# One-hot products for the first two and the last two experts of a streaming encoder step

**Trace summary.** How to read it: one execution, slowest core, us unless ns; L and a number is a source line. 1 busy time by engine, 2 the same in 40 slices (tenths; PEclk the granted TensorE clock), 3 DMA queues, 4 the chain that set the end, 5 groups by cost and what they waited for, 6 DMA issues and landing times.

```text
span 876.6 us, 11529 instructions
## 1 busy us (share of the span) xinstructions
PE 747.5 (85%) x4650; PEld 443.4 (51%) x4650; DVE 191.1 (22%) x482; ACT 116.8 (13%) x279; POOL 123.5 (14%) x220
## 2 busy tenths in 40 slices
PE   5999999999999999979999988777887888878840
PEld 3676665556746656534555454444453544545420
DVE  2002433245331534211111111011011110101114
ACT  3101311023221422000000000000000000000001
POOL 2110000100010001421221211111121121211123
PEclk9999999999999998879999999999999999999985
DMA  8955962420277236399999999999999999999924
GB/s 257 377 217 223 317 211 96 169 83 1 96 261 275 96 120 250 109 382 385 404 413 410 407 415 406 402 404 403 410 413 414 419 415 420 419 414 419 372 82 138
DMA packets 71607, 261.40 MB, mean 298 GB/s; under 512 B 14055, under 2 KB 30463, under 8 KB 62960
## 3 DMA queue, kind: packets, MB, share of 16 engines
q1 hardware_dynamic: 62192, 244.54, 71.7%
q0 software_dynamic: 8192, 16.27, 5.4%
q10 hardware_dynamic: 1184, 0.04, 0.1%
HBM read 249.37 MB, written 24.97 MB: 313 GB/s over the span
## 4 chain that ended last, share of the span: by engine, by line
PE 51%; DMA 36%; SPq 5%; DVE 3%; issue 2%; POOL 2%; ACT 1%; ACTq 0%; POOLq 0%; DVEq 0%
PE pA L1079 12%; DMA ring<-in_w_exp_gate 11%; PE pA L1493 10%; DMA ring<-in_w_exp_up 9%; PE pA L1085 7%; DMA ahead<-in_w_exp_gate 7%; SPq L542 5%; DMA ahead<-in_w_exp_up 5%; PE pS L1514 3%; PE pA L1102 3%; DMA ring<-in_w_in 1%; DMA zone<-hn_d,idx_cur 1%; PE pTr L1480 1%; PE pS L1168 1%; PE pA L1112 1%
## 5 line engine op out<-in xcount | busy, mean ns | idle before, releaser
L1493 PE MATMUL pA<-ring,zone 128*64 128x256 f32 x1536 | 180.6, 389 | 29.0 <-DMA ring<-in_w_exp_up 24.7
L1493 PEld LDWEIGHTS pA<-ring,zone 128*64 128x64 f32 x1536 | 113.7, 140 | 97.1 <-DMA ring<-in_w_exp_up 38.8
L1514 PE MATMUL pS<-ring,zone 128*64 128x512 f32 x384 | 87.7, 598 | 18.6 <-DVE zone L1901 15.5
L1079 PE MATMUL pA<-hT,ring 128*128 128x320 f32 x320 | 88.1, 434 | 1.6 <-DVE hT L1588 1.2
L1890 DVE TENSOR_TENSOR zone<-zone,pA 128x256 f32<-128x256 f32 x32 | 13.5, 422 | 306.2 <-ACT zone L992 306.2
L1493 PE MATMUL pA<-ahead,zone 128*64 128x256 f32 x512 | 66.1, 416 | 13.0 <-DMA ahead<-in_w_exp_up 11.7
L1079 PEld LDWEIGHTS pA<-hT,ring 128*128 128x128 f32 x320 | 60.0, 190 | 26.0 <-DVE hT L1588 1.4
L1493 PEld LDWEIGHTS pA<-ahead,zone 128*64 128x64 f32 x512 | 40.6, 150 | 38.8 <-DMA ahead<-in_w_exp_up 16.9
L1514 PEld LDWEIGHTS pS<-ring,zone 128*64 128x64 f32 x384 | 27.4, 136 | 63.5 <-issue 42.5
L999 ACT ACTIVATE zone<-pS 128x512 f32<-128x512 f32 x32 | 19.1, 597 | 302.2 <-PE pS L1514 302.2
L722 POOL COPY idx_cur<-srow 64x1 uint32 (+1 forms) x32 | 5.7, 179 | 317.8 <-PE pTr L1480 312.2
(11 more groups left out here) (272 smaller groups left out, 698.2 us busy)
## 6 DMA issues: line engine op xcount, KB each, us to landing
ring<-in_w_exp_gate SPq DMA_DIRECT2D x24, 2048.0 KB, 31.4
ring<-in_w_exp_up SPq DMA_DIRECT2D x24, 2048.0 KB, 36.4
ring<-in_w_exp_down SPq DMA_DIRECT2D x24, 2048.0 KB, 35.3
ahead<-in_w_exp_gate SPq DMA_DIRECT2D x8, 2048.0 KB, 31.3
ahead<-in_w_exp_up SPq DMA_DIRECT2D x8, 2048.0 KB, 37.4
ahead<-in_w_exp_down SPq DMA_DIRECT2D x8, 2048.0 KB, 35.1
ring<-in_w_in SPq DMA_DIRECT2D x6, 2048.0 KB, 13.8
y_d<-zeros SPq DMA_DIRECT2D x1, 8192.0 KB, 43.2
```

What stands on the lines that cost most here:

```text
L1079: last = mm(bank[:, 0:n], w[:, c, m * P:(m + 1) * P], xT[:, c, 0:n], start=c == 0, stop=c == C - 1)
L1493: last = mm(pA[b][half * SLOTS:(half + 1) * SLOTS, x * HF:(x + 1) * HF], xeT[:, b, c, :], w[:, c, half * HF:(half + 1) * HF], start=c == 0 ...
L1514: last = mm(pS[b][half * SLOTS:(half + 1) * SLOTS, 0:512], aT[:, b, f % 2, (f // 2) * SLOTS:(f // 2 + 1) * SLOTS], w[:, f, half * 512:(hal ...
```

**Old kernel.**

| | before |
|---|---|
| median of 3 timed runs | 880.99 us (880.88 to 913.42) |
| the profiled execution, its own time | 878.33 us |
| its span | 876.6 us, 11529 instructions |
| PE / PEld / DVE / ACT / POOL busy | 85% / 51% / 22% / 13% / 14% |
| moved | 261.40 MB, mean 298 GB/s |

**Task.**

```
def hier_moe(h, ...):                       # h = rmsnorm(x, g_ffn), 320 tokens
    l1 = x @ w_r1 + b_r1;  grp = argmax(l1)               # one of 4 groups
    l2 = x @ w_r2 + b_r2;  top 2 of the group's 8 experts  # gate: 320 x 32, two entries a row
    for e in range(32):
        a = silu(x @ w_g[e]) * (x @ w_u[e])
        y = y + gate[:, e:e+1] * (a @ w_d[e])
    return y
x = x + hier_moe(rmsnorm(x, g_ffn), ...)
out = rmsnorm(x, g_final)
```

**Modification.** Four things, by what they do:

1. **Output of cross-attention.** The sample tile's two column halves are computed side by side in the two halves of one bank (`out_sample`, one place `("co", 2, 0)` instead of two). PE turns `xres` itself (`transpose_result`) and not the scaled `hn`; the reciprocal root enters afterwards, in the router's logits and in `in_place`. `hn` is still made and stored.
2. **Counting.** `pos` is written with 6 products and not 9.
3. **Experts 0 and 1.** `list`, its indices, the two gathers and six `keep_warm` products go. PE multiplies `in_place` by `xres` (`pick_rows`, six products of 512 columns, into `pS[1]`), ACT and DVE copy a half each to `picked`, PE turns it (8 transposes), and DVE makes both experts' `xeT` in two instructions (`picked_in`). POOL clears the gather buffer.
4. **Experts 30 and 31.** Their rows are neither stored nor gathered. DVE makes one-hot matrices with the gates in them (`last_lists`, `last_one_hot`), PE turns them beside expert 1 (`turn_last`), DVE keeps the result (`last_kept`). At the end `last_rows(e, t)` multiplies them by `ysb` into PSUM, and `add_last` adds that to `xres`. `take_rows` waits for the down product of expert 30 and for the stores of experts 0 to 29, writes into `ring`, and so is issued ahead of the last down product. The last two experts of PE, DVE and POOL are taken out of their loops, and DVE's branch on the largest count now stands ahead of expert 30.

The diff, cut to these:

```diff
...
-        ygat = zone[:, 0:6144].rearrange("p (t k d) -> p t k d", t=TILES, k=2)
+        ygat = ring[:, RING_F * 4096:RING_F * 4096 + 6144].rearrange("p (t k d) -> p t k d", t=TILES, k=2)
...
+        picked = hn[:, 1, :]
...
+        last_sums = [[pS[0][:, 0:512], pS[0][:, 512:1024]], [pTr[0][:, :], pTr[1][:, :]],
+                     [pA[0][0:NS_TOK, :], pA[1][0:NS_TOK, :]]]
...
+            def take_rows(table, downs, gates, stored):
+
+                pool.wait_ge(y_ready, downs)
+                pool.wait_ge(gate_read, gates)
+                for b in range(2):
+                    pool.wait_ge(y_stored[b], 16 * stored)
...
-            gather(0, 0, True)
-            gather(1, 1, True)
-
+            pool.memset(xg[:, :, :], 0.0)
...
+            most = pool.value_load(cnti[0:1, 0:1], min_val=0, max_val=NTOK)
             rows_out(NE - 3, 1)
-            rows_out(NE - 2, 0)
-            rows_out(NE - 1, 1)
...
             with pool.Else():
-                take_rows(y_d[0:SLOTS * NE, :], NE)
+                take_rows(y_d[0:SLOTS * NE, :], NE - 1, NE - 1, NE // 2 - 1)
...
+            act.wait_ge(rows_picked, 1)
+            act.activation(picked[:, 0:512], pS[1][:, 0:512], ACT.Copy).then_inc(picked_copied, 1)
...
-            act.activation(sg[:, 0, 0:1], ones[:, 0:1], ACT.Copy).then_inc(moe_done, 1)
...
+            def out_sample():
+                t_out(pe, "ox", 2)
+                bank = take_a("co", 2, 0)
+                for c in range(M4):
+                    for half in range(2):
+                        last = mm(bank[half * NS_TOK:(half + 1) * NS_TOK, :], hT[:, c, NP_TOK:NTOK], w[:, c, half * 512:(half + 1) * 512],
+                                  start=c == 0, stop=c == M4 - 1)
+                last.then_inc(a_ready, 1)
+
+            def transpose_result(t):
+                for half in range(2 if t < 2 else 1):
+                    a_out(pe, "co", t, half)
+                transpose_rows_of(xres[0:ROWS[t], t, :], "ffn", t, ROWS[t])
...
+            transpose_result(0)
+            out_sample()
+            transpose_result(1)
...
-            transpose_norm(N_FFN + 2, "ffn", 2, ROWS[2])
+            transpose_result(2)
...
+            pe.wait_ge(sq_done, N_FFN + 3)
             keep_warm(pS[0], 3)
...
-            for t in range(TILES):
-                for x in range(t + 1):
-                    last_one = x == t
-                    mm(bank[0:ROWS[t], NE * t:NE * t + NE], (stri if last_one else ones)[0:ROWS[x], 0:ROWS[t]],
-                       mboth[0:ROWS[x], x, :], start=x == 0, stop=last_one)
-            for t in range(TILES):
...
+            mm(bank[:, 0:NE], stri[:, :], mboth[:, 0, :], start=True, stop=True)
+            for t in range(2):
+                after = bank[:, NE * (t + 1):NE * (TILES + 1)].rearrange("p (a e) -> p a e", e=NE)
+                mm(after, ones[:, :], mboth[:, t, :].unsqueeze(1).to_broadcast([P, TILES - t, NE]), start=t == 0, stop=False)
+            for t in range(1, TILES):
+                mm(bank[0:ROWS[t], NE * t:NE * t + NE], stri[0:ROWS[t], 0:ROWS[t]], mboth[0:ROWS[t], t, :], start=False, stop=False)
+            mm(bank[:, NE * TILES:NE * (TILES + 1)], ones[0:ROWS[2], :], mboth[0:ROWS[2], 2, :], start=False, stop=True).then_inc(a_ready, 1)
...
-            pe.wait_ge(in_place_ready, 1)
-            bank = take_a("list")
-            for e in range(2):
-                for t in range(TILES):
-                    last = mm(bank[0:SLOTS, e:e + 1], in_place[0:ROWS[t], t, e, :], tokf[0:ROWS[t], t:t + 1], start=t == 0, stop=t == TILES - 1)
-            last.then_inc(a_ready, 1)
...
+            def pick_rows():
+
+                pe.wait_ge(in_place_ready, 1)
+                for half in range(2):
+                    cs = slice(half * 512, half * 512 + 512)
+                    for t in range(TILES):
+                        last = mm(pS[1][:, cs], in_place[0:ROWS[t], t, :, :].rearrange("p e s -> p (e s)"),
+                                  xres[0:ROWS[t], t, cs], start=t == 0, stop=t == TILES - 1)
+                    last.then_inc(rows_picked, 1)
+                pe.wait_ge(picked_copied, 2)
+                src = picked.rearrange("s (p c) -> s c p", c=C)
+                for half in range(2):
+                    for c in range(4):
+                        last = nc.tensor.transpose(pTr[half][:, c * P:(c + 1) * P], src[:, 4 * half + c, :], ident[:, :])
+                    last.then_inc(xt_ready, 1)
...
+                if after_last:
+                    pe.wait_ge(to_last_ready, 1)
...
                 if late_rows:
+                    turn_last()
                     transpose_rows(base + i + 1, 0)
...
+            def turn_last():
+
+                pe.wait_ge(in_last_ready, 1)
+                for e in range(2):
+                    for t in range(TILES):
+                        last = nc.tensor.transpose(pS[1][:, e * 512 + OFF[t]:e * 512 + OFF[t] + ROWS[t]], in_last[0:ROWS[t], t, e, :],
+                                                   ident[0:ROWS[t], 0:ROWS[t]])
+                last.then_inc(last_turned, 1)
+
+            def last_rows(e, t):
+
+                pe.wait_ge(y_copied, NE - 1 + e)
+                for half in range(2):
+                    last = mm(last_sums[t][half], to_last[half * SLOTS:(half + 1) * SLOTS, e, OFF[t]:OFF[t] + ROWS[t]],
+                              ysb[half * SLOTS:(half + 1) * SLOTS, e, :], start=e == 0, stop=e == 1)
+                if e:
+                    last.then_inc(last_added, 1)
...
+                        expert(base, x, rows=x < SLOTS_W - 2)
+                    last_rows(0, 0)
+                    turn_act(NE - 1, 1)
+                    last_rows(0, 1)
+                    down(base, SLOTS_W - 1)
+                    last_rows(0, 2)
+                    for t in range(TILES):
+                        last_rows(1, t)
...
-            keep_warm(pS[0], 5)
-            transpose_rows(0, 0)
-            transpose_rows(1, 1)
-            keep_warm(pS[0], 1)
+            pick_rows()
...
-            nv.tensor_tensor(lg[:, 0:2, :], a_bank("route")[:, 0:2 * R].rearrange("p (t r) -> p t r", t=2),
-                             brb[:, :].unsqueeze(1).to_broadcast([P, 2, R]), ALU.add)
-            nv.tensor_tensor(lg[0:64, 2, :], a_bank("route")[0:64, 2 * R:3 * R], brb[0:64, :], ALU.add).then_inc(a_used[A[("route",)] % 2], 1)
+            dve.wait_ge(rstd_done, N_FFN + 3)
+            for t in range(TILES):
+                ins = nv.scalar_tensor_tensor(lg[0:ROWS[t], t, :], a_bank("route")[0:ROWS[t], t * R:t * R + R],
+                                              ffn_rstd(t), brb[0:ROWS[t], :], ALU.mult, ALU.add)
...
+                    ins = nv.tensor_scalar(in_place[0:ROWS[t], t, e, :], iota_slot[0:ROWS[t], :], place2[0:ROWS[t], t, e:e + 1],
+                                           ffn_rstd(t), ALU.is_equal, ALU.mult)
...
+            def picked_in(half):
+                dve.wait_ge(xt_ready, half + 1)
+                nv.tensor_tensor(xeT[:, :, 4 * half:4 * half + 4, :].rearrange("p b c s -> p c b s"),
+                                 pTr[half][:, :].rearrange("p (c b s) -> p c b s", c=4, b=2),
+                                 gcol[:, 4, 4 * half:4 * half + 4].unsqueeze(2).unsqueeze(3).to_broadcast([P, 4, 2, SLOTS]),
+                                 ALU.mult).then_inc(xe_ready, 1)
...
+
+                dve.wait_ge(last_turned, 1)
+                nv.tensor_copy(to_last, pS[1][:, :].rearrange("p (e t) -> p e t", e=2)[:, :, 0:NTOK]).then_inc(to_last_ready, 1)
...
-                    rows_in(0, 0)
-                    rows_in(1, 1)
+                    dve.wait_ge(hn_stored[1], 16)
+                    dve.wait_ge(rows_picked, 2)
+                    nv.tensor_copy(picked[:, 512:1024], pS[1][:, 512:1024]).then_inc(picked_copied, 1)
+                    for half in range(2):
+                        picked_in(half)
+                    last_lists()
+                    last_one_hot()
...
+                    last_kept()
...
+            def add_last(t, done):
+
+                rows = ROWS[t]
+                dve.wait_ge(last_added, t + 1)
+                if t == 0:
+                    nv.tensor_tensor(xres[:, t, :], xres[:, t, :], pS[0][:, :], ALU.add).then_inc(done, 1)
+                    return
+                for half in range(2):
+                    x = xres[0:rows, t, half * 512:(half + 1) * 512]
+                    ins = nv.tensor_tensor(x, x, last_sums[t][half], ALU.add)
+                ins.then_inc(done, 1)
...
+            with dve.Else():
+                expert(NE - 2, 0, rows=False)
+                expert(NE - 1, 1, rows=False)
...
+                sum_both(0)
+                sum_both(1)
+                add_last(0, xfin_ready)
+                sum_both(2)
+                add_last(1, xfin_ready)
+                add_last(2, xfin_ready)
+            for t in range(TILES):
+                final(t)
...
```

216 lines of the change are left out of this document (128 added, 88 removed).

**Effect.** Run time went down by 1.6%.

The change takes the kernel from a median of 880.93 us to 867.66 us, four executions each; the ratio is 0.9835, with a 95% interval of 0.9807 to 0.9862, so 12.2 to 17.0 us less. The forecast was 863.7 us, between 860.0 and 869.0. A change of less than 2% was the case to which the prediction gave the highest chance, 0.57. What tells the two groups apart is what most of the experiments ask.

A forecast was written before the change was run, and what follows sets the result against it. Expert weights on the DMA line bound the kernel's long middle stretch, so only its beginning and what follows it could gain: front 5.3 plus end 12.0, 17.3 off the median 880.99, gives 863.7 us, range 860.0 to 869.0.

The forecast's parts named there:

- Cold front: Rival: picks and first gate product at half clock, front worth 0.8, total gain 12.8, 868.2 us; chance 0.14.
- signs named in the prediction: Expected in the changed profile: sample output 3.6, in_place to gate product 9, up block near 361, gathers one us early.
- The bound: Expert weights fill the DMA line, some 467 us from expert 2's first up block to the last up product, unchanged.
- Slower: Rival: the earlier start changes the full stretch's rate; 3.7% less would cost 17.3 us; chance 0.03.
- The end: After the last up product: one-hot products and earlier gathers finish DVE at 857.2, not 869.24; gain 12.0 us.
- the fourth gathered block: Gathers at the end: the fourth usable 10.9 behind the first issue, plus 0.5 for weights still in flight.
- Gathers in the way: Rival: early gathers delay the last down product's weights by 4, end worth 8.0, 867.7 us; chance 0.11.
- Sample output: Cross-attention output of the sample tile: 16 rows in 3.58 side by side instead of 7.08; gain 3.5.
- Counting: Count ahead of the one-hot matrix: 12 rows in 1.55 instead of 18; gain 0.8, extra factor in the matrix 0.
- The step that failed: POOL's clearing of the gather buffer lies before the places are known, so it was given cost 0.
- Picked rows: From in_place to the gate product: 9.1 instead of 10.98, gain 1.9, between 2.8 and -1.0.
- The first products: Gate product behind the picks' transposes: clock falls for part of one product, costing 0.9, bounds 0 and 2.5.

The follow-up runs named there:

- memset_early: The change with POOL clearing the gather buffer before, not behind, its wait for the stores of the normed rows; 862.83 us, ratio 0.9799.
- gathers_late: The change with the six gathers of the end waiting for the last down product, not for that of expert 30; 876.56 us, ratio 0.9943.
- clear_on_cast: The change with POOL's clearing started by a DVE semaphore just ahead of the casts of the expert numbers, so that it always meets them; 865.99 us.
- warm_gap: memset_early plus two unread dense products, one behind the picks and one behind their transposes; 862.47 us, ratio 0.9788.
- the two halves of the change: The kernel before with parts 1 to 3 alone, 876.67 us, ratio 0.9943; and with part 4 alone, 869.77 us, ratio 0.9862.

**Why the prediction was right, and where it was not.**

The time lay in the range, 4.0 above the forecast, and the direction and the two places of the gain were right. It lay outside the narrower 861.5 to 866.0 that the forecast gave itself, and next to the 868.2 of the rival *Cold front*. In the profiled execution the front gained 0.8, which is that rival's number, but not by that rival's terms: the picks took 7.79 and not the 9.1 that it takes from the half clock, and the clearing, which it doesn't hold, cost 1.6. That the two sums meet is luck. Of the signs named in the prediction, the sample output and the gathers came; the way from `in_place` to the gate product (10.8 for about 9) and the first up block (367.24 for about 361) did not come in that execution, and the stretch was 1.0 longer than the 467 above which I would be wrong.

The front term by term, in gains over the kernel before, from the start of the transposes on:

| | forecast | the change, profiled | `memset_early` |
|---|---|---|---|
| sample output, up to the logits | 3.5 | 4.0 | 4.0 |
| logits to the count | 0 | -1.8 | -0.4 |
| count to the end of `in_place` | 0.8 | 0.0 | 0.3 |
| picked rows, to the gate product | 1.9 | 0.2 | 2.0 |
| first products, to the up block | -0.9 | -1.5 | -1.7 |
| front | 5.3 | 0.8 | 4.2 |

Step by step:

*The bound.* The full stretch is 467.99 long, and between 466.4 and 468.4 in all profiled executions of all kernels. So neither the earlier gathers nor the earlier start changed its length by more than 1.6, and the rival *Slower*, at 17, has nothing for it.

*The end.* Forecast 23.9 behind the last up product, measured 24.67, so 11.2 of 12.0. The gathers were issued 0.9 ahead of that product, as forecast; the last down product ended 841.73 + 3.65 - 835.23 = 10.15 behind its start (forecast 843.5 - 833.33 = 10.2). A pair of `last_rows` took 1.13, for 1.0. The term that was mis-sized is the fourth gathered block, which let DVE go on 12.8 behind the first issue and not 11.4. In the traces of the other kernels with early gathers it took 10.9 to 14.4, in `gathers_late`, beside no weights, 11.4; the first block took 841.70 - 834.33 = 7.4 beside the last weights and 851.65 - 846.70 = 4.95 without them. In `memset_early` and `clear_on_cast`, where the last up product did not wait for its weights and the gathers were issued 0.5 behind its start, DVE used the first block 5.5 and 5.6 behind its issue. That points to the weights of expert 31 delaying the gathers; it is argued from these traces and was not tested alone. The other way round, the rival *Gathers in the way*, did not come: the last down product began right behind the pair of one-hot products ahead of it (840.67 + 1.13 = 841.80) and waited for no weights. The first root's pair took 1.27 + 0.57 = 1.84, for 1.9, and each time POOL's first instruction ended 0.05 behind the DVE instruction beside it (850.98 + 1.27 against 849.62 + 2.58). That agrees with the rule of the Trainium skill, SBUF — State Buffer, section "Who interferes with whom", that the prediction cited for the roots.

*Sample output.* 16 rows in 3.65, as forecast. From the transposes to the logits it is 12.27 for 16.25 before, 4.0 and not 3.5. The other 0.5 comes from an edit that the list of the change does not name, the wait of the logits products for each half of `hT` and not for both:

```diff
             def route_tile(t):
-                for half in range(2):
-                    t_out(pe, "ffn", t, half)
                 for c in range(C):
+                    if c % 4 == 0:
+                        t_out(pe, "ffn", t, c // 4)
```

With it the last tile's products start 1.17 behind its transposes (338.29 - 337.12), before 1.75 (340.70 - 338.95), and while DVE is still writing the second half (to 337.81 + 0.92 = 338.73). Turning `xres` spared a wait of some 0.3: the transposes began at 337.12, and `hn` of that tile was ready only at 336.29 + 1.15 = 337.44. Against it, the three logits instructions took 0.57, the two before 0.33.

*Counting.* About 0.3 instead of 0.8 up to the end of `in_place` in `memset_early`: the products got shorter, but `in_place`, whose one factor more was set at 0, took 1.42 for 1.07.

*The step that failed* is the sentence that POOL's clearing of the buffer "lies before the places are known" and the cost of 0 that followed from it. It does lie before, and just there it meets casts on the path. The same section of the Trainium skill, SBUF — State Buffer, says that of VectorE's instructions copies, casts and tensor_scalar can, under conditions on their operands, take the port pair that GpSimd uses, and that whoever issues first holds it for its whole instruction. I had drawn on that section for the last norm and not asked it about the one new instruction of POOL. The trace agrees: a cast of 1.80 for 0.24, a TENSOR_SCALAR of 0.84 for 0.17, and TENSOR_TENSOR unmoved at 0.43.

*Picked rows.* Forecast 9.1 from the end of `in_place` to the gate product, bounds 8.2 and 12.0. In the profiled execution it is 362.00 - 351.21 = 10.79, with the picks at half clock for 3.6 of their 7.79; in `memset_early` it is 356.58 - 347.58 = 9.00. So the term was right for an execution in which the clearing meets no cast, but the picks in it took 6.00, at the full clock, and not 6.2 with a slow beginning. That beginning rested on a misreading of the earlier trace rows: the clock that fell at 339.5 is not the one that rose at 356.5. Between the two the kernel before ran at 1.00 from 346.5 to 350.0.

*The first products.* I took 0.9 for a clock that falls for part of one product. It fell for most of it in every profiled execution without dense products in that gap, but for the one of `clear_on_cast`: 5.24 from the gate product to the up block in the change, 5.40 in `memset_early`, 3.71 before. That is 1.5 to 1.7, inside the bounds of 0 and 2.5. The rule of the Trainium skill on transposes, TensorE: Matmul & The Clock Gate, section "Part 4: PE-mode transpose", which I set beside *Cold front*, spoke for this, and `warm_gap`, where dense products in the gap made it 3.7, agrees with it. The trace of `clear_on_cast` does not: with the same transposes in the gap its first products kept the full clock, 3.72. So transposes in the gap did not always bring the clock down.

Together: the two halves of the change, by their ratios, gave 5.0 and 12.2, 17.2 for the forecast 17.3, and `memset_early` measured 862.8 and 863.0 for 863.7. That they meet so closely is in part luck: in the traces the front of `memset_early` and the end of the change add up to 4.22 + 11.24 = 15.46, with terms too large and too small. The change itself lost a part of that to a collision that meets some of its executions: the middle of its ten times is 866.5, that of the eleven of `memset_early` 862.85, with the kernel before at 880.9 to 881.5 beside them.
